# Two gathered picks share TensorE's array by quarters in the last quarter of an expert gather, and all 46 gate units are computed early

## What was changed

From group 204 to group 250 the two picks of a group are summed together. The diagonal matrix of a pick has only two 64x64 blocks that are not zero, so one pick's blocks take the two straight quarters of the array and the other's the two crossed quarters; the crossed sums go to two other banks with their halves exchanged, and VectorE adds these banks in four half-height additions at the end. Of these groups every fourth is left out by TensorE and added by VectorE as a whole, in place of every second pick; groups 251 to 254 are summed by TensorE alone, pick by pick. All 46 gate units are computed early, and four places of the filler ask for fewer steps.

```diff
-EARLY = 40
+EARLY = 46
...
-VECTOR_EVERY = 2
+VECTOR_EVERY = 4
+QUARTERS = range(Z_FROM, LAST_GROUP - 4)
...
 def by_vector(p):
-    return Z_FROM <= p // GROUP < LAST_GROUP and p % VECTOR_EVERY == VECTOR_EVERY - 1
+    return group_by_vector(p // GROUP)
+
+def group_by_vector(g):
+    return g in QUARTERS and g % VECTOR_EVERY == VECTOR_EVERY - 1
+
+def sums_up_to(g):
+    return sum(not group_by_vector(n) for n in range(g + 1))
...
-                            act.wait_ge(summed, g - RINGS + 1)
+                            act.wait_ge(summed, sums_up_to(g - RINGS))
...
+                def add_crossed():
+                    dve.wait_ge(summed, sums_up_to(QUARTERS[-1]))
+                    dve.wait_ge(vector_added, vector_picks(GROUP * HEADS * GROUPS))
+                    for c in range(2):
+                        for half in range(2):
+                            part = x[half * 64:half * 64 + 64, TT - 1, c * 512:(c + 1) * 512]
+                            nc.vector.tensor_tensor(part, bank[c][64 - half * 64:128 - half * 64], part, ALU.add
+                                                    ).then_inc(crossed_added, 1)
...
-                    if lows < LOWS_BESIDE and low_group(lows) <= g:
+                    while lows < LOWS_BESIDE and low_group(lows) <= g:
...
+                    if g == QUARTERS[-1] + 2:
+                        add_crossed()
...
+                def quarter_sums(g, t):
+                    straight, crossed = picks(g)
+                    pe.wait_ge(arrived[g % RINGS], 16 * GROUP * (g // RINGS + 1))
+                    pe.wait_ge(diag_ready, tensor_picks(crossed + 1))
+                    for c in range(2):
+                        here = slice(D + c * 512, D + (c + 1) * 512)
+                        for half in range(2):
+                            part, other = slice(half * 64, half * 64 + 64), slice(64 - half * 64, 128 - half * 64)
+                            nc.tensor.matmul(bank[2 * t + c][part], diag[part, straight % SLOTS, part],
+                                             uv[part, straight % SLOTS, here], start=False, stop=False)
+                            mm = nc.tensor.matmul(bank[c][other], diag[part, crossed % SLOTS, part],
+                                                  uv[part, crossed % SLOTS, here], start=g == QUARTERS[0], stop=g == QUARTERS[-1])
+                    mm.then_inc(summed, 1)
...
-                    if g < LAST_GROUP:
+                    if g in QUARTERS:
+                        if g == QUARTERS[0]:
+                            pe.wait_ge(kv_kept, 4)
+                        if not group_by_vector(g):
+                            quarter_sums(g, t)
+                    elif g < LAST_GROUP:
                         pe.wait_ge(arrived[g % RINGS], 16 * GROUP * (g // RINGS + 1))
-                    for p in picks(g):
+                    for p in picks(g) if g not in QUARTERS else ():
...
-                            continue
                         pe.wait_ge(diag_ready, tensor_picks(p + 1))
...
                 then_fill(6)
-                then_fill(8)
+                then_fill(6)
...
-                then_fill(8)
+                then_fill(4)
...
-                    fill.pe(pe, 7)
+                    fill.pe(pe, 6)
...
-                fill.pe(pe, 6)
+                fill.pe(pe, 2)
```

More of the change, by code:

```diff
@@ L1154 @@
                    if n == QUERIES + DT + EARLY_UNITS or low_group(n) > LAST_GROUP)
-assert all(low_group(n) < low_group(n + 1) for n in range(FIRST_LOW, LOWS_BESIDE - 1))
+assert all(low_group(n) <= low_group(n + 1) for n in range(FIRST_LOW, LOWS_BESIDE - 1))
 def merge_and_experts(nc, w, bank, cols, const, ident, subkeys, z_store, attnT, h2T, peer_uv, x, gain, gain_row, mem, mem_store,
@@ L1237, in merge_and_experts @@
         z_kept, last_act, last_dve = (st.sem(n) for n in ("z_kept", "last_act", "last_dve"))
-        vector_added = st.sem("vector_added")
+        vector_added, crossed_added = st.sem("vector_added"), st.sem("crossed_added")
         iota = const.whole("iota").rearrange("p (a b) -> p a b", a=TOPK)
@@ L1341, in _ @@
                     if n == EARLY - RING:
-                        sp.wait_ge(summed, LAST_GROUP - 1)
+                        sp.wait_ge(summed, sums_up_to(LAST_GROUP - 2))
                     w.load(sp, r0 + Z_UNITS + RING + n + 1)
@@ L1608, in _ @@
                     if g >= RINGS:
-                        pool.wait_ge(summed, g - RINGS + 1)
+                        pool.wait_ge(summed, sums_up_to(g - RINGS))
                         if vector_picks(GROUP * (g - RINGS + 1)):
@@ L1739, in add_rows @@
                                                            x[:, TT - 1], ALU.mult, ALU.add).then_inc(vector_added, 1)
+                def add_crossed():
[6 more added lines that the diff above has]
+                                                    ).then_inc(crossed_added, 1)
                 def finish(t):
-                    dve.wait_ge(summed, groups_up_to(t))
+                    dve.wait_ge(summed, sums_up_to(groups_up_to(t) - 1))
                     if t == TT - 1:
-                        dve.wait_ge(vector_added, vector_picks(GROUP * HEADS * GROUPS))
+                        dve.wait_ge(crossed_added, 4)
                     for c in range(2):
@@ L2183, in _ @@
                         pe.wait_ge(first_kept, QUERIES)
-                    if g < LAST_GROUP:
+                    if g in QUARTERS:
[4 more added lines that the diff above has]
+                    elif g < LAST_GROUP:
                         pe.wait_ge(arrived[g % RINGS], 16 * GROUP * (g // RINGS + 1))
-                    for p in picks(g):
+                    for p in picks(g) if g not in QUARTERS else ():
                         if g == LAST_GROUP:
                             pe.wait_ge(last_arrived[p % GROUP], 16)
-                        if by_vector(p):
-                            continue
                         pe.wait_ge(diag_ready, tensor_picks(p + 1))
@@ L2196, in _ @@
                                                   stop=(n == last_of(t) and p % TOPK == TOPK - 1))
-                    mm.then_inc(summed, 1)
+                    if g not in QUARTERS:
+                        mm.then_inc(summed, 1)
                     beside(g)
```

## The computation

```python
def peer_ffn(h, w_query, sub_keys, expert_u, expert_v):
    q = (hc @ w_query).reshape(TOKEN_CHUNK, PEER_HEADS, 2, PEER_HALF)
    ...
    expert_idx = jnp.take_along_axis(cand_idx, pos, axis=-1)   # 8 heads x 16 picks a token
    gate = jax.nn.softmax(top_s, axis=-1)
    u = expert_u[expert_idx]
    act = jax.nn.gelu(jnp.einsum('thkd,td->thk', u, hc).astype(jnp.float32), approximate=False)
    vv = expert_v[expert_idx]
    return jnp.einsum('thk,thkd->td', (gate * act).astype(hc.dtype), vv)

def second_block(...):
    h = rms_norm(x, norm_g[l])
    p = h @ w_in[l]            # among others the 46 tiles of 128 columns called gate units here
    ...
```

## Where the time went without the edit

| what | before |
|---|---|
| time, median of three | 2429.7 us |
| profiled execution's span | 2427.3 us |
| TensorE matmuls busy | 2150.1 us (89%) |
| VectorE busy | 1761.6 us (73%) |
| ScalarE busy | 852.8 us (35%) |
| DMA, mean over the span | 295 GB/s |
| matmuls of diag x v, L2193 | 1844 records, 871.0 us busy |
| short steps of the filler, L320 | 640 records (160 steps), 88.5 us busy |

### Its profile

The page is one execution under the profiler, slowest core; times in us unless marked ns, Lnnn a source line. Parts: engine busy times, 40 slices in busy tenths (PEclk is TensorE's granted clock), DMA queues, the critical chain, the costliest instruction groups (busy, mean ns, idle before and its releaser), DMA issues. The chain is left out here.

```text
span 2427.3 us, 34942 instructions
## 1 busy us (share of the span) xinstructions
PE 2150.1 (89%) x12592; PEld 1438.8 (59%) x12592; DVE 1761.6 (73%) x3986; ACT 852.8 (35%) x1969; POOL 698.4 (29%) x574
## 2 busy tenths in 40 slices
PE   8999899998989898877777888789999998988999
PEld 6887566764444444423233333367777788877777
DVE  7999696678676767667777667789887675457663
ACT  4222665233323333232333223433333342225631
POOL 0000312353433333434343333444334100001133
PEclk9999999999999999999999999999999999999999
DMA  4333214599999999999999999999999852353152
GB/s 156 104 104 113 74 53 147 201 389 371 420 421 418 418 415 418 413 420 395 422 420 421 413 416 411 407 405 419 420 421 422 319 197 91 94 154 135 64 184 96
DMA packets 137915, 714.85 MB, mean 295 GB/s; under 512 B 14736, under 2 KB 25360, under 8 KB 71952
## 3 DMA queue, kind: packets, MB, share of 16 engines
q0 software_dynamic: 73728, 536.90, 53.5%
q1 hardware_dynamic: 64016, 175.72, 20.6%
HBM read 691.07 MB, written 21.50 MB: 294 GB/s over the span
## 5 line engine op out<-in xcount | busy, mean ns | idle before, releaser
L2193 PE MATMUL bank<-peer_uv,peer_diag 128*128 128x512 f32 x1844 | 871.0, 614 | 206.5 <-ACT peer_diag L1567 195.9
L1932 DVE SCALAR_TENSOR_TENSOR peer_uv<-peer_uv,h 128x1024 f32<-128x1024 f32 x512 | 620.6, 1223 | 345.6 <-DMA peer_uv<-in_peer_uv,peer_index 345.3
L1613 POOL DMA_INDIRECT peer_uv<-in_peer_uv,peer_index x512 | 551.8, 1078 | 855.3 <-PE bank L2193 590.0
L2193 PEld LDWEIGHTS bank<-peer_uv,peer_diag 128*128 128x128 f32 x1844 | 338.6, 194 | 647.9 <-issue 647.1
L169 PE MATMUL bank<-hT_high,weight_low 128*128 128x384 f32 (+1 forms) x952 | 345.7, 363 | 0.0
L167 PE MATMUL bank<-hT_high,weight_high 128*128 128x512 f32 (+1 forms) x744 | 322.2, 433 | 5.7 <-POOL weight_low L250 2.3
L242 POOL TENSOR_TENSOR weight_low<-weight_ring,weight_high 128x1024 fp32r<-128x1024 f32 x46 | 111.8, 2429 | 598.7 <-ACT weight_high L225 598.7
L1560 ACT ACTIVATE peer_gelu<-peer_dots 128x2 f32<-128x2 f32 (+1 forms) x257 | 52.2, 203 | 656.9 <-DVE peer_uv L1932 656.5
L168 PE MATMUL bank<-hT_low,weight_high 128*128 128x512 f32 (+1 forms) x744 | 275.0, 370 | 0.0
L225 ACT ACTIVATE weight_high<-weight_ring 128x1024 fp32r<-128x1024 f32 x145 | 153.1, 1056 | 297.4 <-PE bank L169 271.9
L1567 ACT ACTIVATE peer_diag<-const,peer_weight 128x128 f32<-128x128 f32 x461 | 162.8, 395 | 232.5 <-DVE peer_weight L1728 230.2
(11 more groups left out here) (469 smaller groups left out, 3138.5 us busy)
## 6 DMA issues: line engine op xcount, KB each, us to landing
weight_ring<-in_weights SPq DMA_DIRECT2D x224, 512.0 KB, 4.0
peer_uv<-in_peer_uv,peer_index POOLq DMA_INDIRECT x512, 12.0
z_store<-fill_stage SPq DMA_DIRECT2D x30, 256.0 KB, 2.4
z_store<-early_stage SPq DMA_DIRECT2D x40, 192.0 KB
merge_z<-z_store SPq DMA_DIRECT2D x8, 768.0 KB, 6.5
raw_query<-in_weights SPq DMA_DIRECT2D x12, 512.0 KB, 4.4
merge_z<-z_store SPq DMA_DIRECT2D x12, 512.0 KB, 4.6
raw_out<-in_weights SPq DMA_DIRECT2D x6, 512.0 KB, 6.8
```

The costliest lines, as they stand in the source:

```text
L1613: pool.indirect_dma_start(uv[:, p % SLOTS], None, peer_uv, bass.IndirectOffsetOnAxis(index[:, n % 2, p % TOPK:p % TOPK + 1], 0)).then_inc( ...
L1932: nc.vector.scalar_tensor_tensor(uv[:, p % SLOTS, 0:D], uv[:, p % SLOTS, 0:D], 1.0, h2[:, t], ALU.mult, ALU.mult, accum_out=dots[:, p % TO ...
L2193: mm = nc.tensor.matmul(bank[2 * t + c][:], diag[:, p % SLOTS], uv[:, p % SLOTS, D + c * 512:D + (c + 1) * 512], start=(n == first_of(t) a ...
```

## A guess before measuring

The prediction took transfers to bound the last quarter, at 421 GB/s. It summed +10 us for the units' bytes, +4 for the last groups and -19 behind the gather to -5 us: 2424 us, 2404 to 2452 in 8 of 10 cases.

## Timing with the edit

Slower: a run takes 0.73% more time than it did.

The kernel became slower: 2449.4 us (median of six, 2446.4 to 2457.7) against 2433.2 us beside it, a ratio of 1.0073, 95% interval 1.0057 to 1.0089. Each kernel has one trace, so a difference of a few us in one stretch can be chance.

The account below looks back on a forecast made before the run.

Parts of the forecast that it names:

- the last quarter's term: Last quarter of the expert gather: six further units bring 4.3 MB, 10 us at 421 GB/s, on the path.
- TensorE's further half us of steps in a group: Last quarter: TensorE gets 0.96 steps more per group, 0.5 us, paid back by quartered sums in three groups of four.
- Four blocks together: Quartered groups of the last quarter: if four blocks run together, two picks cost one pick's 1.95 us.
- The rival that only two blocks run together: Quartered groups take 3.9 us, TensorE about 7.7 us per group against 6.7; kernel near 2465 us; slower overall 0.30.
- The groups summed pick by pick at the end: Four unquartered groups before the last: TensorE sums both picks, about 4 us more.
- What comes back behind the gather: Behind the gather: 48 full-width fill steps go (38 us), 24 part steps come (13 us); 19 of 25 us counted won.

## Review

### Why the prediction was wrong

**The main cause.** The forecast was a kernel 5 us faster: 10 us more for the new units' transfers, 4 us for the last groups, 19 us won behind the gather. The change made it 16.1 us slower (2449.4 against 2433.2 us) because the expert gather's last quarter no longer runs at the pace of its transfers. It took 362.2 us where it had taken 334.2, and the transfers fell from 417 to 395 GB/s. Of the 28.0 us, 8.9 are the 3.7 MB more that are moved; 19 are the lower rate. Two things hold the stage up, and each is enough alone: the six further units, which are the larger, and the whole groups that VectorE adds, which cost 13.4 us with 40 units but only 2.1 us more once the six units are there.

| early units | VectorE adds | last quarter | TensorE busy, idle in it | rate | kernel (the kernel before beside it) |
|---|---|---|---|---|---|
| 40 | every second pick (the kernel before) | 334.2 us | 312.3, 22.0 us | 417 GB/s | 2433.2 us |
| 40 | every fourth group | 346.7 us | 311.4, 35.3 us | 400 GB/s | 2453.8 us (2431.3) |
| 40 | nothing | 333.3 us | 321.0, 12.3 us | 417 GB/s | 2438.6 us (2433.6) |
| 46 | every second pick | 358.7 us | 335.7, 23.0 us | 399 GB/s | 2441.3 us (2431.3) |
| 46 | every fourth group (the change) | 362.2 us | 329.0, 33.2 us | 395 GB/s | 2449.4 us (2433.2) |
| 46 | nothing | 360.1 us | 345.2, 14.9 us | 398 GB/s | 2448.5 us (2431.3) |

Where VectorE adds nothing or every fourth group, TensorE sums by quarters; with every second pick it sums the other pick in one piece.

**First, the six further units.** The gather grew by 24.5 us with the old sums, by 15.5 us with every fourth group left to VectorE and by 26.8 us with none. Their bytes are about 9 us of that at 417 GB/s. TensorE's busy time grew by 23.4, 17.6 and 24.1 us in the same pairs, and its idle time hardly changed (by 1.1, -2.1 and 2.7 us): the gather grew by about what TensorE has to do for the units' steps, so TensorE had no time to spare for them. It is clearest where the waits are smallest. With 46 units, nothing left to VectorE and ScalarE no longer copying out two finished units in a row, TensorE was busy 343.8 of 356.2 us and waited 2.4 us at most, and between 1590 and 1900 us VectorE waited for gathered rows 3.2 us in all, against 25.3 us with 40 units. There TensorE's own work sets the pace, and not the transfers. This is read from the traces; a run with the units' steps but not their loads, or the other way round, was not made.

Late weight tiles come on top of it in some of these kernels. ScalarE waits for a tile, and VectorE behind ScalarE; both take their work in program order, so that row additions and the freeing of gather buffers stand behind a weight: one issue of the gather waited 10.7 us so with 46 units and the old sums, 13.8 us in the whole change. What this chain costs is not shown by a run. With 40 units and nothing left to VectorE the waits for weights came to 190 us, against 174 us in the whole change, and the gather kept its pace; with 46 units and no row additions on VectorE at all it still took 360.1 us. The runs that reordered the chain did not remove it: with VectorE's part in preparing the weights put behind its row additions the kernel took 2452.7 us, with a wait of TensorE of 11.9 us instead, and with ScalarE's double copies taken apart the gather fell by only 1.3 us (old sums) and 3.9 us (nothing left to VectorE). The loads themselves did not become slower: between 1640 and 1900 us the median from a weight's issue to its landing was 10.6 us before and 10.0 us in the change. What keeps tiles late stays open; a deeper ring of weight tiles, which would tell, was not tried.

**Second, VectorE's share in whole groups.** With 40 units, leaving every fourth group to VectorE cost 13.4 us of the gather (346.7 against 333.3 us) and 15 us of the kernel (2453.8 against 2438.6). TensorE has no sum in such a group, runs through its steps, and then stands idle at the next diagonals, over 2.5 us nine times where the kernel before never did; the buffers of the whole group come free only when both its rows are added. The quarters themselves cost the gather nothing.

**The step that failed: the last quarter's term.** The forecast took the transfers as the bound after the change as well, and so added the new bytes alone, 10 us; TensorE's further half us of steps in a group was to be paid back by the sums that it leaves to VectorE in every fourth group. The bytes were right (8.9 us). But TensorE's busy time rose by 16.7 us, in part because its granted clock was 0.96 on average where it had been 1.00, and its idle time by 11.3 us. That averages fitted (TensorE with about 6.3 us of work in a group of 6.7 us) was taken to mean that nothing waits. It did not look at the order within groups: which group has no sum, when buffers come free, and whether a weight tile still comes in time at 9.1 steps a group. The term measured 28.0 us.

**Four blocks together: right.** A quartered group took 1.95 us for two picks, as long as one pick before. The rival that only two blocks run together, which would have ended near 2465 us, did not happen; the time went up for another reason. The Trainium skill, TensorEngine Tiling (Array Packing), Key Properties, says that tiles work independently, and the trace agrees: four records start within 0.02 us. The same page's Gotcha 1: PSUM Pressure says that different row tiles cannot use one PSUM bank at the same time; here both row halves write the same bank, in different partitions, and the four still run together, so the measurement decides against it for this form.

**The groups summed pick by pick at the end: mis-sized.** Counted at 4 us; the tail, from the last dot product to the last early step, grew by 7.9 us in the change. With 46 units and the old sums it grew by 0.8 us only, so it belongs to the new sums. Without whole groups and with 40 units it was 4.1 us longer than before, and with the quarters kept up to group 253 it was 1.8 us longer, but the kernel no faster (2439.3 against 2438.6 us). With the new sums it was 22.4 to 23.5 us in every kernel whose gather was late and 19.6 us where it was on time, so part of it is probably TensorE coming late out of the gather.

**What comes back behind the gather: counted too high.** 19 us were counted, 8.3 measured between the two traces (36.0 us behind at the last early step, 27.7 at the last matmul), and 8.6 to 15.3 in the other five traces with 46 units. The two attentions, where the full-width steps went, gave 14.1 us (12.1 to 14.6 in all six). The stretches ahead of them lost 7.2 us, 4.4 of them between the recurrence and the sliding attention. There the granted clock was lower, as the windows view shows for that stretch and for the attentions, first before, then after:

```profile
2170.30:2214.40 44.10, 36.57 (x273) 33.00 (x273) 26.99 (x52) 20.38 (x38) 0.00 (x0) 0.85 0.66 210
2214.40:2309.10 94.70, 83.67 (x536) 61.61 (x537) 67.83 (x240) 62.53 (x188) 19.08 (x8) 1.00 0.23 76
```

```profile
2209.10:2257.60 48.50, 39.55 (x256) 34.94 (x257) 27.16 (x51) 20.27 (x38) 0.00 (x0) 0.75 0.61 190
2257.60:2338.20 80.60, 69.74 (x537) 54.51 (x537) 63.53 (x240) 54.93 (x184) 4.70 (x2) 0.98 0.28 89
```

The smaller fill is not shown to be the reason: with 40 units and the old fill the same stretch took 50.9 us at a clock of 0.77 in one run, 53.4 us at 0.71 in another and 46.6 us at 0.82 in a third. In all ten traces its length times its granted clock comes to 36 to 39 us, so with either fill it is about as long as the clock makes it. What sets the clock there was not settled.

One thing behind the gather stays unexplained. The three kernels with 40 units and the new sums have the fill of the kernel before, and yet, in one trace of each, they took 497.6 to 501.6 us from the last early step to the last matmul, where the kernel before took 488.4. So the new sums seem to cost 9 to 13 us there too, which would be why the kernel with 40 units and nothing left to VectorE, with its gather back at 333.3 us, still took 2438.6 us against 2433.6. And against the same sums with 40 units the smaller fill gave more than 8.3 us: 18.6 with every fourth group left to VectorE and 28.5 with none.

### What to carry to other kernels

A stage in which the transfers bound is not safe for more work because every engine's average is below the transfers' time: TensorE was busy 93% of this one, and some 23 us more of steps made it about that much longer. Ask for each buffer what frees it, and whether an engine that works in program order can stand in front of that behind something else; measure the stage's GB/s after the change, since a fall from 417 to 395 shows the new bound at once. A helper's share in whole groups leaves the other engine idle: it cost 13.4 us here, while the kernel before, where the helper takes one pick of each group, kept its 417 GB/s. When two parts of a change hold the same stage, undoing one can show little: without the whole groups the gather came back by 2.1 us, with 40 units by 15.5, and all the way (333.3 us) only with both undone. And look at the whole kernel beside the stage: with 40 units alone the gather was 15.5 us shorter and the kernel no faster (2453.8 against 2449.4 us).

### What the runs showed of the hardware

Four 64x64 blocks with fp32 operands ran together at full rate: sixteen records of 64x512 took 1.95 us, as long as the four records of one full 128x128 product with 2x512 columns. TensorE's granted clock was 1.00 in the 6 us ahead of a stall of 6.85 us, in which it did next to nothing (0.60 us busy of 7.4), and 0.66 in the 5.6 us behind it; the blocks then took 1.08 to 1.11 us instead of 0.64 and each four started 0.85 to 0.88 us behind the last instead of 0.43 to 0.48, so the array ran at the lower of its two levels, 1.2 instead of 2.4 GHz. In the kernel before, whose waits in this quarter were at most 2.13 us, the clock stayed at 1.00.
